# Output projections one tile ahead of the routing turns, the sample tile second, experts' numbers and weights requested sooner, filler products

**Profile.** How to read it: one execution, slowest core, us unless ns; L and a number is a source line. 1 busy time by engine, 2 the same in 40 slices (tenths; PEclk the granted TensorE clock), 3 DMA queues, 4 the chain that set the end, 5 groups by cost and what they waited for, 6 DMA issues and landing times. The chain is left out here.

```text
span 1147.7 us, 14982 instructions
## 1 busy us (share of the span) xinstructions
PE 1045.7 (91%) x4892; PEld 479.4 (42%) x4892; DVE 601.8 (52%) x1294; ACT 413.6 (36%) x920; POOL 124.7 (11%) x197
## 2 busy tenths in 40 slices
PE   4899989999999959979999999964999999999945
PEld 2564433344555434544444444432433333333312
DVE  2500799999899999656665133344122222222246
ACT  5421753640695532557776111120111111111113
POOL 0302000000000003530000000002011111111042
PEclk9999999999999979989999999975899999999987
DMA  9603516620500032544001022126988683776548
GB/s 340 236 11 92 220 40 255 223 77 0 111 1 1 1 92 84 151 145 104 1 1 37 27 84 73 42 112 233 376 328 342 232 299 123 275 259 247 191 153 336
DMA packets 72565, 170.81 MB, mean 149 GB/s; under 512 B 26567, under 2 KB 43063, under 8 KB 62121
## 3 DMA queue, kind: packets, MB, share of 16 engines
q1 hardware_dynamic: 57996, 122.77, 30.5%
q0 software_dynamic: 14496, 47.12, 11.4%
HBM read 237.18 MB, written 23.91 MB: 227 GB/s over the span
## 5 line engine op out<-in xcount | busy, mean ns | idle before, releaser
L1471 PE MATMUL psum<-mem 128*64 128x512 f32 x768 | 174.3, 607 | 2.1 <-ACT mem L1941 1.1
L998 PE MATMUL psum<-mem 128*128 128x512 f32 (+1 forms) x384 | 147.8, 541 | 1.4 <-DVE mem L2009 0.8
L1018 PE MATMUL psum<-mem 128*128 128x512 f32 x320 | 141.1, 596 | 0.0
L1383 PE MATMUL psum<-mem 128*128 128x512 f32 x256 | 111.1, 592 | 0.7 <-issue 0.7
L998 PEld LDWEIGHTS psum<-mem 128*128 128x128 f32 x384 | 71.6, 190 | 69.0 <-issue 58.8
L1471 PEld LDWEIGHTS psum<-mem 128*64 128x64 f32 x768 | 54.3, 139 | 104.5 <-issue 100.3
L1018 PEld LDWEIGHTS psum<-mem 128*128 128x128 f32 x320 | 59.8, 190 | 78.8 <-issue 77.5
L1495 PE MATMUL psum<-mem 128*64 128x512 f32 x384 | 87.6, 598 | 2.4 <-DVE mem L2512 2.4
L2520 DVE TENSOR_TENSOR mem<-psum,mem 128x256 f32<-128x256 f32 x24 | 10.2, 425 | 149.6 <-ACT mem L1949 149.6
L2105 DVE TENSOR_SCALAR_CACHE_REDUCE marks<-mem,top_try_low 128x384 uint16<-128x384 uint16 (+2 forms) x96 | 84.5, 942 | 0.6
L2105 DVE TENSOR_SCALAR_CACHE_REDUCE marks<-mem,top_try 128x384 bf16<-128x384 bf16 (+2 forms) x90 | 79.2, 942 | 0.5
(11 more groups left out here) (398 smaller groups left out, 1365.1 us busy)
## 6 DMA issues: line engine op xcount, KB each, us to landing
mem<-in_w_exp_gate SPq DMA_DIRECT2D x48, 1024.0 KB
mem<-in_w_exp_up SPq DMA_DIRECT2D x48, 1024.0 KB
mem<-in_w_exp_down SPq DMA_DIRECT2D x48, 1024.0 KB
mem<-in_w_ada SPq DMA_DIRECT2D x24, 1024.0 KB, 14.9
y_of_slot<-mem POOLq DMA_DIRECT2D x24, 512.0 KB, 3.9
mem<-in_x_prompt SPq DMA_DIRECT2D x16, 512.0 KB, 4.9
mem<-in_w_in SPq DMA_DIRECT2D x3, 2048.0 KB, 7.7
h_rows<-mem POOLq DMA_DIRECT2D x8, 512.0 KB, 2.9
```

The lines of the kernel that those rows point to most:

```text
L998: mm = pe.matmul(bank[0:rows(i), 0:width], h_t[:, k, cols(i)], w[:, k, 0:width], start=(k == 0), stop=(k == KT - 1))
L1018: mm = pe.matmul(bank[:, 0:n_t], w[:, k, c0:c0 + P], h_t[:, k, t0:t0 + n_t], start=(k == 0), stop=(k == KT - 1))
L1383: mm = pe.matmul(psum[0:r, 2 * (i % 2) + c, :], mix_t[:, k, cols(i)], w_out[:, k, c * 512:(c + 1) * 512], start=(k == 0), stop=(k == KT - 1))
L1471: mm = pe.matmul(psum[half_rows(half), 2 + u, :].rearrange("p (n f) -> p n f", n=2), x_slot_t[:, u, k, half_rows(half)], gate_up_w[2 * u + ...
```

**Starting point.**

| what | before |
|---|---|
| median of three runs | 1147.53 us |
| profiled execution | 1149.42 us, span 1147.7 us |
| TensorE busy | 1045.7 us, 91% |
| VectorE busy | 601.8 us, 52% |
| ScalarE busy | 413.6 us, 36% |
| 757 to 765 us: TensorE busy, granted clock | 3.73 us, 0.84 |
| 765 to 790 us: TensorE busy, granted clock | 7.95 us, 0.50 |
| 790 to 815 us: TensorE busy, granted clock | 19.50 us, 0.70 |
| 815 to 850 us: TensorE busy, granted clock | 35.00 us, 0.97 |

**Reference program.**

```python
    mix = jnp.concatenate([gla_output(go, gr, gla_norm_g, x.dtype), dsa_fn(dq, dk, dv, iq, ik, iw)], axis=-1)
    x = x + g_a * (mix @ w_out)
    h2 = modulate(rms_norm(x, norm2_g), sh_m, sc_m)
    x = x + g_m * hmoe(h2, w_rg, b_rg, w_re, b_re, w_eg, w_eu, w_ed)
...
    we, ei = lax.top_k(jax.nn.softmax(le_g, axis=-1), TOP_K_IN_GROUP)
    weights = pg * we / jnp.sum(we, axis=-1, keepdims=True)
    eid = grp * EXPERTS_PER_GROUP + ei
...
        a = jax.nn.silu(h @ w_eg[e]) * (h @ w_eu[e])
        out = out + gates[..., e:e + 1].astype(h.dtype) * (a @ w_ed[e])
```

**Patch.** The output projections run in the order 0, sample tile, 1 to 7, and one tile further ahead of the turns. The modulation multiplies by `gain2` before the reciprocal root is there, and by the root and adds the shift in one instruction. The experts' numbers of the blocks are made before the slots are split into block and place, and the weights of steps 0 and 1 are requested with no wait for the first gather. The rows that the tail needs are fetched once the last logits are done. Filler products, whose results nobody reads, stand in TensorE's queue at four places. Buffers and waits of the stage are counted by position `p` in the new order in place of the tile's number `i`.

```diff
-        PICKED, GROUPS_CENTRED, EXPERTS_ENDED, TOKENS_MARKED, EXPERTS_KNOWN, WEIGHTS_MARKED, SLOTS_KNOWN = 1, 2, 3, 4, 5, 6, 7
+        PICKED, GROUPS_CENTRED, EXPERTS_ENDED, EXPERTS_KNOWN, TOKENS_MARKED, WEIGHTS_MARKED, SLOTS_KNOWN = 1, 2, 3, 4, 5, 6, 7
...
+        OUT_ORDER = (0, NT, *range(1, NT))
...
             fetch_gate_up(0)
-            sp.wait_ge(s_xs[0], 16)
-            for j in range(STEPS):
-                if j + 1 < STEPS:
-                    fetch_gate_up(j + 1)
+            fetch_gate_up(1)
+            fetch_down(0)
+            fetch_down(1)
+            for j in range(2, STEPS):
+                fetch_gate_up(j)
                 fetch_down(j)
...
+            pool.wait_ge(s_logits, TILES)
+            rep_rows(gate_m, 5, s_tailw)
+            pool.dma_start(final_g, a["final_norm_g"].unsqueeze(0).to_broadcast([P, D])).then_inc(s_tailw, 16)
...
-                if j == 0:
-                    rep_rows(gate_m, 5, s_tailw)
-                    pool.dma_start(final_g, a["final_norm_g"].unsqueeze(0).to_broadcast([P, D])).then_inc(s_tailw, 16)
...
-            def out_project(i):
+            def out_project(p):
+                i = OUT_ORDER[p]
                 r = rows(i)
-                if i >= 2:
-                    pe.wait_ge(s_x1_summed, i - 1)
-                if i == 1:
+                if p >= 2:
+                    pe.wait_ge(s_x1_summed, p - 1)
...
+            def keep_clock(n, bank=6):
+                for _ in range(n):
+                    pe.matmul(psum[:, bank, :], ident, const[:, 0:512], start=True, stop=True)
+
+            out_project(0)
+            for i in range(1, TILES + 2):
+                if i == 1:
+                    out_project(1)
+                if i + 1 < TILES:
+                    out_project(i + 1)
                 if i >= 3:
                     logits(i - 3)
                 if i >= 2:
                     logit_parts(i - 2)
-                if 1 <= i <= TILES:
+                if i == TILES:
+                    pe.wait_ge(s_x1_summed, TILES - 1)
+                    keep_clock(4, bank=3)
+                if i <= TILES:
                     route(i - 1)
             logits(TILES - 1)
-
+            keep_clock(3)
...
             pe.wait_ge(s_routed, EXPERTS_ENDED)
             pe.matmul(psum[0:NS, 3, 0:BLOCKS], expert_col[0:BLOCKS, 0:1].to_broadcast([BLOCKS, NS]), ident[0:BLOCKS, 0:BLOCKS],
                       start=True, stop=True).then_inc(s_ranks, 1)
+            keep_clock(3)
...
+            keep_clock(4)
             turn_x(0)
...
-            def modulate(i):
+                dve.wait_ge(s_x[p % 2], 16 * (TILES // 3 + p // 2 + 1))
+                dve.tensor_tensor(x1[0:r, i, :], x1[0:r, i, :], x_again[0:r, p % 2, :], ALU.add).then_inc(s_x1, 1)
+
+            def modulate(p):
+                i = OUT_ORDER[p]
                 r, g = rows(i), int(i == NT)
-                dve.wait_ge(s_rstd2, i + 1)
+                if p >= 2:
+                    dve.wait_ge(s_h2_turned, p - 1)
+                    dve.wait_ge(s_h2d[p % 2], 16 * (p // 2))
+                dve.wait_ge(s_x1, p + 1)
+                own.did(dve.tensor_tensor(h2[0:r, p % 2, :], x1[0:r, i, :], gain2[0:r, g, :], ALU.mult))
+                dve.wait_ge(s_rstd2, p + 1)
                 own.wait(own.did(dve.reciprocal(rstd[0:r, i:i + 1], rstd[0:r, i:i + 1])))
-                if i >= 2:
-                    dve.wait_ge(s_h2_turned, i - 1)
-                    dve.wait_ge(s_h2d[i % 2], 16 * (i // 2))
-                n = own.did(dve.scalar_tensor_tensor(h2[0:r, i % 2, :], x1[0:r, i, :], rstd[0:r, i:i + 1], gain2[0:r, g, :], ALU.mult, ALU.mult))
-                own.wait(n)
-                dve.tensor_tensor(h2[0:r, i % 2, :], h2[0:r, i % 2, :], shift2[0:r, g, :], ALU.add).then_inc(s_h2, 1)
-
-            for i in range(NT - 1):
-                gate_add(i)
-                modulate(i)
-            gate_add(NT - 1)
-            gate_add(NT)
-            modulate(NT - 1)
-            modulate(NT)
+                dve.scalar_tensor_tensor(h2[0:r, p % 2, :], h2[0:r, p % 2, :], rstd[0:r, i:i + 1], shift2[0:r, g, :], ALU.mult, ALU.add).then_inc(s_h2, 1)
+
+            for p in range(TILES):
+                gate_add(p)
+                modulate(p)
...
             step(dve.tensor_reduce(slot_pair, pick2.rearrange("p n i e -> p (n i) e"), AX.X, ALU.add))
+            dve.wait_ge(s_ranks, 3)
+            blocks = expert_f.rearrange("p h j -> p (h j)")
+            step(dve.tensor_scalar(blocks[0:1, :], psum[0:1, 3, 0:BLOCKS], float(NE - 1), None, ALU.min))
+            own.did(dve.tensor_copy(expert_i[:, :, :], expert_f[0:1, :, :]))
+            own.did(dve.tensor_tensor(is_new_i[:, :, 2:], expert_f[0:1, :, 2:], expert_f[0:1, :, 0:STEPS - 2], ALU.not_equal))
+            own.wait()
+            dve.sem_inc(s_routed, 1)
+
             step(dve.tensor_copy(pair_low_i, slot_pair))
             step(dve.tensor_tensor(pair_low_i, pair_low_i, bits[:, HIGH_BITS:HIGH_BITS + 1].to_broadcast([P, 2 * TILES]), ALU.bitwise_and))
             step(dve.tensor_copy(pair_low, pair_low_i))
@@ -2469,14 +2493,6 @@
             for n in range(2):
                 half_of = slice(n * TILES, (n + 1) * TILES)
                 last = own.did(dve.tensor_tensor(slot_token[:, half_of], slot_block[:, half_of], over(token16, TILES, BLOCKS), ALU.mult))
-            own.wait()
-            dve.sem_inc(s_routed, 1)
-
-            dve.wait_ge(s_ranks, 3)
-            blocks = expert_f.rearrange("p h j -> p (h j)")
-            step(dve.tensor_scalar(blocks[0:1, :], psum[0:1, 3, 0:BLOCKS], float(NE - 1), None, ALU.min))
-            own.did(dve.tensor_copy(expert_i[:, :, :], expert_f[0:1, :, :]))
-            own.did(dve.tensor_tensor(is_new_i[:, :, 2:], expert_f[0:1, :, 2:], expert_f[0:1, :, 0:STEPS - 2], ALU.not_equal))
             own.wait()
             dve.sem_inc(s_routed, 1)
 
```

More of the change, by code:

```diff
@@ L676, in _ @@
             sp.dma_start(b_route[:, N_GROUPS:20], a["b_route_expert"].to_broadcast([P, NE])).then_inc(s_w_route_loaded, 16)
-            for i in range(TILES):
-                if i < 2:
+            for p, i in enumerate(OUT_ORDER):
+                if p < 2:
                     sp.wait_ge(s_qk, len(units))
                 else:
-                    sp.wait_ge(s_x1, i - 1)
-                sp.dma_start(x_again[0:rows(i), i % 2, :], x_dram(i)).then_inc(s_x[i % 2], 16)
+                    sp.wait_ge(s_x1, p - 1)
+                sp.dma_start(x_again[0:rows(i), p % 2, :], x_dram(i)).then_inc(s_x[p % 2], 16)
             we = {n: a[n][0] for n in ("w_exp_gate", "w_exp_up", "w_exp_down")}
@@ L853, in _ @@
             pool.tensor_copy(token16, K("token_no")).then_inc(s_pool_steps, 1)
-            for i in range(TILES):
-                pool.wait_ge(s_h2, i + 1)
-                pool.dma_start(h2_dram[i * P:i * P + rows(i), :], h2[0:rows(i), i % 2, :]).then_inc(s_h2d[i % 2], 16)
+            for p, i in enumerate(OUT_ORDER):
+                pool.wait_ge(s_h2, p + 1)
+                pool.dma_start(h2_dram[i * P:i * P + rows(i), :], h2[0:rows(i), p % 2, :]).then_inc(s_h2d[p % 2], 16)
+            pool.wait_ge(s_logits, TILES)
+            rep_rows(gate_m, 5, s_tailw)
+            pool.dma_start(final_g, a["final_norm_g"].unsqueeze(0).to_broadcast([P, D])).then_inc(s_tailw, 16)
             pool.wait_ge(s_ids_known, 1)
@@ L1370, in _ @@
             pe.wait_ge(s_w_route_loaded, 64)
-            def out_project(i):
+            def out_project(p):
+                i = OUT_ORDER[p]
                 r = rows(i)
-                if i >= 2:
-                    pe.wait_ge(s_x1_summed, i - 1)
-                if i == 1:
+                if p >= 2:
+                    pe.wait_ge(s_x1_summed, p - 1)
+                if p == 1:
                     pe.wait_ge(s_act_steps, OUT_PART_KEPT)
@@ L1379, in out_project @@
                     if i == NT:
-                        mm = pe.matmul(psum[0:r, 2 * (i % 2) + c, :], K("sel4"), out_part[:, c, :], start=True, stop=True)
+                        mm = pe.matmul(psum[0:r, 2 * (p % 2) + c, :], K("sel4"), out_part[:, c, :], start=True, stop=True)
                         continue
                     for k in range(KT):
-                        mm = pe.matmul(psum[0:r, 2 * (i % 2) + c, :], mix_t[:, k, cols(i)], w_out[:, k, c * 512:(c + 1) * 512],
+                        mm = pe.matmul(psum[0:r, 2 * (p % 2) + c, :], mix_t[:, k, cols(i)], w_out[:, k, c * 512:(c + 1) * 512],
@@ L1384, in out_project, with route @@
                                        start=(k == 0), stop=(k == KT - 1))
                 mm.then_inc(s_out_projected, 1)
[L1387 to L1391, removed]
+            def route(p):
+                r = rows(OUT_ORDER[p])
+                pe.wait_ge(s_h2, p + 1)
+                if p >= 1:
+                    pe.wait_ge(s_h2_t, p)
                 for k in range(KT):
```

(87 more changed lines are left out.)

**Forecast.** The prediction took TensorE as the bound except in a serial chain between the last output projection and the first expert products. Its terms, -1.2 + 0.9 + 1.1 - 1.0 - 2.0, gave about -2.2 us: 1145.3 us, range 1141 to 1150.

**Effect.** The edit cost 1.5% of the run time.

The changed kernel takes 1168.05 us (median of 4, 1165.36 to 1168.84) against 1148.05 us of the kernel before beside it: 1.0153 times, 95% interval 1.0134 to 1.0172. By that ratio it is slower by about 17.6 us; the two medians lie 20.0 us apart.

The account below looks back on a forecast made before the run.

Parts of the forecast that it names:

- is again the bound: After the serial chain from about 754.2 us to the first expert products at 796, TensorE limits the kernel again; no loss there.
- The way to a slower kernel that the prediction named: First gather held up 4 to 6 us more by 9 MB of weights, clock low again: about 1151 us; slower 0.21.
- The last projection: Output projections: ends about where it did, sample tile's products moving ahead of it and one full tile's turn behind.
- From there to the first routing step: Last projection's end to routing on VectorE: 14.5 us in place of 15.8, taken as 1.2 us saved.
- the four fillers: In TensorE's queue before the last turn: 3.5 us, most of it behind work that is ready.
- the chain alone: Last projection's end to routing, with one tile left instead of two: 10 to 11 us, before counting the fillers.
- The three steps for the experts' numbers: Now ahead of the slot numbers: 0.9 us more before the gather.
- The gather: First gather, with two steps' weights in the queue: 8.8 us in place of 7.7, 1.1 us more.
- Step 1's wait for weights: TensorE's 0.98 us wait before step 1's products goes, counted as 1.0 us saved.
- The clock: Step 1's products took 9.60 us against 7.09 later; fillers and the missing wait may give 2 us, in part.

**Why the prediction was wrong.**

**What made the kernel slower.** The change moved the requests of two steps ahead, and in doing so turned round the order of all that follow: gate and up of a step, then its down weights, in place of gate and up of the next step ahead of the down weights of this one. SyncE takes its lines in order. All its waits but one came to stand at the down requests (22 waits, 130.2 us from 800 to 1100 us), where before most stood at the gate and up requests (98.8 of 127.1 us). A down request waits until the down products of two steps before have freed the buffer, and these come after the gate and up products whose end frees the buffer for the next gate and up loads. So 4 MB that are needed first were requested 8.3 us after they could have been in the first case (818.57 and 826.91 us) and 8.2 us in the second long one (875.98 and 884.18): some 5 us of it for that wait, the rest for the down requests and for reading the next experts' numbers, which came behind the wait now. In the first case the down loads were themselves left out, so it was no queue of other loads that held up the 4 MB. TensorE waited 15.1 us in five steps and ran two sets of products behind such waits in 9.70 and 8.41 us in place of 7.09. Two runs show that this is the whole loss: with the order alone put back the changed kernel took 1150.52 us, 1.0003 times the kernel before and without one such wait; and the kernel before with the new order alone took 1169.5 us, 1.0168 times, with 15.6 us of such waits.

**The step that failed.** The forecast was 1145.3 us, between 1141 and 1150; 1168.05 us were measured. The prediction ended its sum at step 1 with the sentence that TensorE "is again the bound" after the gather. That holds for the kernel before, in which the steps from 2 on have no wait for weights, and was taken over without asking what keeps it so. The diff showed the new loop, in which down of step j stands ahead of gate and up of step j + 1, and the kernel shows what each of the two waits for. The term was left out, not mis-sized: 19.3 us from step 2 to step 23, where the forecast had none. The way to a slower kernel that the prediction named, a first gather 4 to 6 us later with a low clock behind it, came in part only: the gather landed 1.5 us later.

**The terms that were in the sum**, all together forecast at -2.2 us up to step 2, were -1.36 us as measured from the start of the projections (191.95 to 190.59 us). With the order of requests put back, the same code up to step 2 had -0.24 (191.71 us), so the size of this sum is not settled to a microsecond:

- The last projection was forecast to end where it did. The stretch of projections grew from 119.5 to 120.9 us with the sample tile's products in it, 1.4 us more.
- From there to the first routing step 14.5 us were forecast in place of 15.8; it took 13.6 us, so 2.2 were saved (14.5 is 1.3 under 15.8; the prediction's sum has 1.2). That the four fillers stand ahead of the last turn and delay it was right: `h2` of that tile was ready at 759.61 us and its turn (the transpose on TensorE) began at 763.67. Without the fillers the stretch took 10.1 us, so the 10 to 11 us that the prediction counted for the chain alone were right too.
- The three steps for the experts' numbers were forecast at 0.9 us ahead of the gather. From routing to the gather's issue it took 15.7 us before, 15.6 with the change and 16.4 with all fillers out, so they cost 0.7 us, and with the fillers the product for the slots' tokens gave that back (1.98 us in place of 2.81).
- The gather was forecast to be 1.1 us slower and was 1.5 slower (9.2 us in place of 7.7).
- Step 1's wait for weights went, as forecast. The clock was to give 2 us on top: step 0's products took 9.25 us in place of 8.82 and step 1's 8.74 in place of 9.60, so about 0.4 us came of it. The first turn and the small products between the steps gave another 0.5.

**What the prediction took for a cost and was a gain.** The forecast saw in the early experts' numbers 0.9 us of delay ahead of the gather and no gain. They let the two remaining loads of gate and up of step 0 all but land before the gather starts: without fillers they were requested 6.2 and 5.8 us ahead of it, and the DMA engines moved 418 to 434 GB/s in each microsecond from 777 to 781 us and 180 in the next, in which the gather was issued. In a kernel without fillers whose next loads wait for the gather it landed in 4.5 us; with the numbers late again, in 7.8 us, and that kernel's ratio to the one before went from 0.9923 to 0.9960. The change asked for seven more loads at the same time and so lost this: the gather took 9.2 us. With all fillers and the order of requests as before, holding the later loads back until the gather had landed took 1145.17 us in place of 1150.52. The kernel that keeps the new order of projections and the early experts' numbers, waits for the gather as before, requests as before and has no filler of the change took 1139.79 us, 0.9923 times the kernel before (0.9902 to 0.9944).

On this the Trainium skill, page "DMA: Bandwidth & Descriptors", section "Issuing engines are not separate DMA queues", states that transfers started by different engines run on the same 16 DMA engines and interleave. The runs agree: the gather is GpSimd's and the loads are SyncE's, and the gather took 4.5, 7.8 or 9.2 us as the loads lay ahead of it, beside it, or beside and behind it.

**What the parts were worth, by the runs.** With the early requests, the fillers and the early experts' numbers all left out, the kernel took 1146.09 us, 0.9960 times the one before; what is left of the change there is the new order of the projections, the shorter modulation and the earlier fetch of the tail's rows. The early experts' numbers brought it to 0.9923. The early requests, in the old order from step 2 on, took it back to 0.9967, the fillers on top of them to 1.0003, and the new order of the requests to 1.0153. Of these steps only the early numbers have intervals that touch (0.9942 against 0.9944).

**What stays open.** The ten fillers behind the logits were neither shown to cost nor to help: with them 0.9937 (0.9922 to 0.9952), without them 0.9923 (0.9902 to 0.9944). Fillers with the next loads held back until the gather had landed were followed by step 0's products at 7.09 us, but step 1's then waited 3.1 us for weights and ran in 9.24 us. Whether enough weights for step 1 could be had without delaying the gather was tried in one way only (one more MB ahead of the gather), and the gather paid for it.

**What to carry to other kernels.**

When requests of a prefetch are moved, write down for each load what frees its buffer and when it is needed, in the order in which the issuing engine takes its lines: a wait for a later event in front of a load that is needed sooner takes the lead away in every step, not only in those that were meant. What the engine must do between such a wait and the next request (here reading the next experts' numbers) is delayed with it. That an engine has no gaps in the profile says that the present order feeds it, not that any order does. And a filler product is work in an in-order queue: place it only where the next real product is known to be later than its end.

**What the runs showed that was not expected.**

A gather of 128 rows took 4.5 us from issue to its first use when the loads before it had all but landed, 7.8 us beside 2 MB requested 0.9 and 0.5 us before, and 8.9 to 9.2 us with the nine loads of two steps requested around it. Filler products that raised the clock for step 0 did not make the two steps shorter: after a wait of 3.1 us in step 1 the products took 9.24 us, at a granted clock that was 1.00 in the stretch before (788 to 796 us) and 0.78 in the one they ran in (804 to 814 us), while a step 0 that started at the low level (0.71 from 788 to 798 us) was followed by a step 1 at 7.09 us. Windows of the kernel with ten fillers:

```profile
788.00:796.00 8.00, 7.65 (x37) 2.85 (x38) 0.10 (x1) 1.96 (x3) 0.45 (x1) 1.00 0.85 315
796.00:804.00 8.00, 4.95 (x80) 4.60 (x78) 0.33 (x1) 1.62 (x3) 0.94 (x1) 0.85 1.01 423
804.00:814.00 10.00, 10.00 (x39) 3.78 (x40) 0.31 (x1) 0.39 (x1) 0.00 (x0) 0.78 0.60 250
```

The columns are the stretch, its length, busy time and instructions of TensorE, its weight loads, VectorE, ScalarE and GpSimd, then the granted clock, the DMA share and GB/s. TensorE was busy for 4.95 of 8 us in the middle stretch, and DMA was full.
